# Prompt attention with its query tiles in the order 4, 5, 0, 1, 2, 3, 6, 7, and the search of the other masks in the blocks of the first two

### What is the reference?

```python
def dsa_attention(q, k_all, v_all, qi, ki_all, w_idx, q_pos, n_sel):
    ...
        admissible = key_chunk[None, :] <= (pb // CHUNK)[:, None]
        dots = jnp.einsum('bthd,bsd->bths', qib, ki_all, preferred_element_type=F32)
        score = jnp.einsum('bth,bths->bts', wb.astype(F32), jax.nn.relu(dots))
        score = jnp.where(admissible[None], score, -jnp.inf)
        sel_val, sel_idx = lax.top_k(score, n_sel)
        ...
        logits = jnp.einsum('btkgd,btskd->btkgs', qg, kg, preferred_element_type=F32) * scale
        logits = jnp.where(valid[:, :, None, None, :], logits, -jnp.inf)
        p = jax.nn.softmax(logits, axis=-1).astype(vg.dtype)
        o = jnp.einsum('btkgs,btskd->btkgd', p, vg)
```

### Which lines change?

The list of blocks, and with it that of the groups, takes the tiles in the order 4, 5, 0, 1, 2, 3, 6, 7. The query buffers and their waits go by a tile's turn instead of its number. The rest of the search is placed more densely: a sign step every 2 half-steps instead of every 3, a piece of the prompt's masks at each of the half-steps 1 to 12 instead of every other of 1 to 23, and the samples' finish at the half-steps 22 to 28 instead of every other of 56 to 68. So all of it stands in the sixteen blocks of tiles 4 and 5; before, it stood in the blocks of tiles 0, 1, 3 and 4. No operation is added or left out.

```diff
--- before.py
+++ after.py
@@ -2107,8 +2107,10 @@
     inv_rows, inv_of = idle("ap_inv_rows", [2 * GROUP, GROUP, P]), idle("ap_inv_of", [P, GROUP, P])
     sel_half = idle("ap_sel_half", [2 * GROUP, P])
     own_head = take("ap_own_head", [2 * GROUP, GROUP])
-    blocks = [(t, j) for t in range(PT) for j in range(QB)]
-    groups = [(t, p) for t in range(PT) for p in range(2)]
+    order = SEARCHED[1] + tuple(range(SEARCHED[1][0])) + SEARCHED[-1]
+    turn_of = {t: n for n, t in enumerate(order)}
+    blocks = [(t, j) for t in order for j in range(QB)]
+    groups = [(t, p) for t in order for p in range(2)]
 
 
     LAG, TAIL, AHEAD = 2, GROUP, QB - 2
@@ -2129,7 +2131,7 @@
     def value_parts(t, part):
         return [c for c in range(t + 1) if max(0, c - 1) == part]
 
-    SIGN_STEP, first_sample = 3, env["sample_steps"]
+    SIGN_STEP, first_sample = 2, env["sample_steps"]
     settled = SIGN_STEP * (BITS - first_sample)
 
     with ExitStack() as ctx:
@@ -2153,10 +2155,10 @@
         def _(sp):
             sp.dma_start(sel_half[:, :], io["sel_half"]).then_inc(consts_in, 16)
             sp.dma_start(own_head[:, :], io["own_head"]).then_inc(consts_in, 16)
-            for t in range(PT):
-                if t >= 2:
-                    sp.wait_ge(q_lo_set, QB * (t - 1))
-                sp.dma_start(q[:, t % 2], io["q_t"][:, :, t * P:(t + 1) * P].rearrange("j p t -> p j t")).then_inc(q_in[t % 2], 16)
+            for n, t in enumerate(order):
+                if n >= 2:
+                    sp.wait_ge(q_lo_set, QB * (n - 1))
+                sp.dma_start(q[:, n % 2], io["q_t"][:, :, t * P:(t + 1) * P].rearrange("j p t -> p j t")).then_inc(q_in[n % 2], 16)
             sp.wait_ge(mask_set, 1)
             sp.dma_start(io["mask_t"], mask_s[:, :]).then_inc(mask_out, 16)
             sp.wait_ge(maxed, searched + 2)
@@ -2170,7 +2172,7 @@
             pool.tensor_tensor(k_lo[:, :, 0:T_PROMPT], k_sb[:, :, 0:T_PROMPT], k_hi[:, :, :].bitcast(F32), ALU.subtract)
             for n, (t, j) in enumerate(blocks):
                 pool.wait_ge(q_hi_set, n + 1)
-                pool.tensor_tensor(q_lo[:, j], q[:, t % 2, j], q_hi[:, j].bitcast(F32), ALU.subtract).then_inc(q_lo_set, 1)
+                pool.tensor_tensor(q_lo[:, j], q[:, turn_of[t] % 2, j], q_hi[:, j].bitcast(F32), ALU.subtract).then_inc(q_lo_set, 1)
 
         @block.tensor
         def _(pe):
@@ -2244,10 +2246,10 @@
         def _(act):
             def split_q(n):
                 t, j = blocks[n]
-                act.wait_ge(q_in[t % 2], 16 * (t // 2 + 1))
-                if t:
+                act.wait_ge(q_in[turn_of[t] % 2], 16 * (turn_of[t] // 2 + 1))
+                if n >= QB:
                     act.wait_ge(qk_done, scores_up_to(n - QB))
-                act.activation(q_hi[:, j], q[:, t % 2, j], ACT.Copy).then_inc(q_hi_set, 1)
+                act.activation(q_hi[:, j], q[:, turn_of[t] % 2, j], ACT.Copy).then_inc(q_hi_set, 1)
 
             def copy_inv(u):
                 act.wait_ge(inv_done, u + 1)
@@ -2315,8 +2317,8 @@
                     search_p.finish_part(dve, score, mask_p[:, mask_at(t):mask_at(t + 1)], ties_p[:, 0:score.shape[1]], m, part - 2)
 
             PROMPT_PARTS = [(m, part) for m in range(2) for part in range(2 + Search.PARTS)]
-            finish_at = settled + 2 * len(PROMPT_PARTS) + 2
-            assert finish_at + 2 * FINISH_PARTS <= 2 * blocks.index((SEARCHED[-1][0], 0))
+            finish_at = max(settled, len(PROMPT_PARTS)) + 2
+            assert finish_at + FINISH_PARTS <= 2 * blocks.index((0, 0))
             dve.wait_ge(consts_in, 32)
 
             def maxima(n, c):
@@ -2369,12 +2371,10 @@
                     step, at = divmod(u, SIGN_STEP)
                     if at == SIGN_STEP - 1 and step < BITS - first_sample:
                         decide_samples(dve, env, first_sample + step)
-                    part, at = divmod(u - 1, 2)
-                    if at == 0 and 0 <= part < len(PROMPT_PARTS):
-                        finish_prompt(*PROMPT_PARTS[part])
-                    part, at = divmod(u - finish_at, 2)
-                    if at == 0 and 0 <= part < FINISH_PARTS:
-                        finish_samples(part)
+                    if 0 <= u - 1 < len(PROMPT_PARTS):
+                        finish_prompt(*PROMPT_PARTS[u - 1])
+                    if 0 <= u - finish_at < FINISH_PARTS:
+                        finish_samples(u - finish_at)
             dve.drain()
```

### What did one profiled run look like?

The page is one execution under the profiler, slowest core; times in us unless marked ns, Lnnn a source line. Parts: engine busy times, 40 slices in busy tenths (PEclk is TensorE's granted clock), DMA queues, the critical chain, the costliest instruction groups (busy, mean ns, idle before and its releaser), DMA issues. The chain is left out here.

```text
span 3555.5 us, 49756 instructions
## 1 busy us (share of the span) xinstructions
PE 3315.7 (93%) x19412; PEld 3006.1 (85%) x19412; DVE 2119.3 (60%) x3935; ACT 1168.3 (33%) x1961; POOL 242.2 (7%) x366
## 2 busy tenths in 40 slices
PE   5999999979999999999789958999899999999996
PEld 4999999979999999998645944556798999999996
DVE  5677777765555455556788666654425555555556
ACT  4443333341111111114348757774513111111112
POOL 3000000010000000001000011000020000000002
PEclk8999999979999999999669978999999999999998
DMA  2111111101111111112012210107611111111111
GB/s 95 43 44 49 43 44 48 43 22 54 36 42 42 42 48 42 36 44 92 14 36 77 96 45 19 38 18 242 228 44 39 42 42 48 42 36 42 48 36 68
DMA packets 58444, 196.40 MB, mean 55 GB/s; under 512 B 7080, under 2 KB 23472, under 8 KB 53616
## 3 DMA queue, kind: packets, MB, share of 16 engines
q1 hardware_dynamic: 54080, 172.64, 15.0%
q0 software_dynamic: 4144, 20.71, 1.5%
HBM read 170.84 MB, written 22.49 MB: 54 GB/s over the span
## 5 line engine op out<-in xcount | busy, mean ns | idle before, releaser
L292 PE MATMUL ff1lin<-ff1h_hi,ff1w_hi 128*128 128x384 f32 x1056 | 354.7, 336 | 7.0 <-DVE ff1w_lo L286 5.6
L292 PE MATMUL ff0lin<-ff0h_hi,ff0w_hi 128*128 128x384 f32 x1056 | 353.8, 335 | 4.4 <-DVE ff0w_lo L286 4.4
L293 PE MATMUL ff1lin<-ff1h_lo,ff1w_hi 128*128 128x384 f32 x1056 | 353.8, 335 | 0.0
L294 PE MATMUL ff1lin<-ff1h_hi,ff1w_lo 128*128 128x384 f32 x1056 | 353.8, 335 | 0.0
L293 PE MATMUL ff0lin<-ff0h_lo,ff0w_hi 128*128 128x384 f32 x1056 | 353.3, 335 | 0.0
L294 PE MATMUL ff0lin<-ff0h_hi,ff0w_lo 128*128 128x384 f32 x1056 | 353.2, 335 | 0.0
L292 PE MATMUL hg_lin<-hg_h_hi,hg_w_hi 128*128 128x384 f32 x768 | 266.3, 347 | 16.9 <-POOL hg_h_lo L165 15.4
L293 PE MATMUL hg_lin<-hg_h_lo,hg_w_hi 128*128 128x384 f32 x768 | 258.9, 337 | 0.0
L294 PE MATMUL hg_lin<-hg_h_hi,hg_w_lo 128*128 128x384 f32 x768 | 258.6, 337 | 0.0
L292 PEld LDWEIGHTS ff1lin<-ff1h_hi,ff1w_hi 128*128 128x128 f32 x1056 | 199.0, 188 | 8.9 <-DVE ff1w_lo L286 6.3
L1144 DVE TENSOR_TENSOR x<-x,ff1lin 128x384 f32<-128x384 f32 x264 | 141.8, 553 | 102.7 <-PE ff1lin L294 101.8
(11 more groups left out here) (428 smaller groups left out, 7475.3 us busy)
## 6 DMA issues: line engine op xcount, KB each, us to landing
ff_raw<-in_weights SPq DMA_DIRECT2D x132, 512.0 KB, 3.6
hg_raw<-in_weights SPq DMA_DIRECT2D x40, 512.0 KB, 3.6
as_keys<-in_cache_k SPq DMA_DIRECT2D x16, 1024.0 KB, 5.5
as_vals<-in_cache_v SPq DMA_DIRECT2D x8, 2048.0 KB, 10.3
se_keys<-in_cache_ki SPq DMA_DIRECT2D x8, 1024.0 KB, 4.9
pb_raw<-in_weights SPq DMA_DIRECT2D x12, 512.0 KB, 3.6
x<-in_x SPq DMA_DIRECT2D x3, 1536.0 KB, 7.5
x_keep<-x POOLq DMA_DIRECT2D x1, 4608.0 KB, 18.6
```

The source lines that it names most:

```text
L292: pe.matmul(out, w_hi, x_hi, start=start, stop=False)
L293: pe.matmul(out, w_hi, x_lo, start=False, stop=False)
L294: return pe.matmul(out, w_lo, x_hi, start=False, stop=stop)
```

### What were the times without the change?

| | |
|---|---|
| time, median of 3 runs | 3559.93 us (3559.32 to 3561.26) |
| profiled execution: its time | 3557.32 us |
| profiled execution: its span | 3555.5 us |
| PE busy | 3315.7 us (93%) |
| PE weight load busy | 3006.1 us (85%) |
| DVE busy | 2119.3 us (60%) |
| ACT busy | 1168.3 us (33%) |
| POOL busy | 242.2 us (7%) |

### What was predicted before the run?

It took DVE as the limit in tiles 4 and 5 with the search, at 93 us. Minus 40 us removed plus 33 added gave 7 us less: 3553 us, 8 in 10 between 3536 and 3570.

### What happened to the run time?

The kernel needs nearly the same time, 0.30% more.

The kernel after the change took 3570.72 us (median of 10 runs, 3566.00 to 3578.33) against 3559.62 us before (10 runs beside them): 1.0030 times as long, 95% interval 1.0021 to 1.0038. It is 11 us slower. Its profiled execution spans 3567.5 us; that of before spanned 3555.5.

The account below looks back on a forecast made before the run.

Parts of the forecast that it names:

- the 33 us: Tiles 4 and 5: time the moved search adds, 29 to 35 us, from 103 to 109 us against 74 undisturbed.
- Removed, 40 us: Old search places: about 25 us saved in tiles 0 and 1, 15 more in seven blocks with the samples' finish.
- The 25: Tiles 0 and 1: estimated search cost, from 59.3 us measured against 34 us estimated without search.
- the line through the mean paces of later blocks: Paces of 3.07 and 4.63 us a block, continued down to tiles 0 and 1 as 2.1 us a block.
- Tiles 4 and 5 at 103 to 109 us with the search: Sixteen blocks: DVE the limit with 93 us, about 47 own and 46 search, packed at 85 to 90%.
- Tiles 4 and 5 at 74 us undisturbed: Sixteen blocks without search: 74 us, with DVE doing about 47 us of it and ACT 54.
- The order by itself, put at nothing: Prompt attention: the forecast sum held only search removed and added, with no term for the tile order.
- The other side: Tiles 4 and 5: denser pieces starve PE, 71 busy us become over 125, about 3571 us; slower by over 0.2%: 0.21.

### Why was the prediction wrong?

The prediction was 3553 us, 7 us faster: 40 us of search removed from tiles 0, 1, 3 and 4, and 33 us added in tiles 4 and 5, where it counted on idle time of DVE. The kernel became 11 us slower, 3570.72 us, just past the upper bound of 3570. The step that failed is the 33 us: in the new order the search added 44.5 us, 40.6 of them in tiles 4 and 5.

**The main cause is the density of the mask pieces on DVE.** The change does the twelve pieces that finish the prompt's masks in six and a half blocks instead of twelve. In the new order with the old, looser spacing the kernel took 3563.80 us, 1.0007 times before (0.9997 to 1.0016), no measurable loss. With only those pieces made dense it took 3568.93 us, 1.0026 times (1.0015 to 1.0037). With the same density but all pieces moved behind each block's maximum it was 1.0022 (1.0013 to 1.0032). With one piece a block, even between the two parts of the maximum, it was 1.0004 (0.9994 to 1.0014). So it is how many pieces fall into a block, not where in the block they stand, and not the signs: sign steps every 2 half-steps alone gave 0.9995 (0.9986 to 1.0005).

The density explains the loss. That the gain failed as well has another reason: the search was no cheaper in large tiles. Up to the end of tile 6 it cost 36.5 us in the old order as it was, and in the new order 38.4 us with the old spacing and 34.1 with the signs closer; placed densely it cost 42.7 us in the old order and 44.5 in the new. Each of these is read from one trace.

**What the traces show of it.** In tile 4, one piece a block (with the closer signs) makes 43.71 us, and two pieces a block, behind the maximum, 53.66. That is 9.95 us more for 8.8 us more of DVE work (33.16 and 41.98 us busy), while ACT does nearly the same (39.25 and 40.11). The waits of the exponent on ACT for a maximum from DVE rise from 1.3 to 9.0 us, which is most of it. Against no search at all (29.98 us, DVE busy 19.04, ACT 22.57) even one piece a block costs 13.7 us; there ACT, with 16.7 us more to do than without the search, is the fullest engine, so that price is not DVE's alone. In the first half of tile 5 the work was cheaper: with the looser pieces DVE was busy 7.2 us longer there than with the pairs (20.14 against 12.94 us), and the stretch took only 2.1 us longer (24.26 against 22.17; 18.84 without search). Dense placing keeps the work in tile 4 and leaves the cheaper stretch unused: over those twelve blocks 75.8 against 68.0 us, and 75.6 in the changed kernel. Whether pairs would cost as much later in the phase was not tried. The Trainium skill (PSUM — Partial Sum Buffer, Engine vs sequencer instructions) says that VectorE's queue is strict FIFO. The trace agrees: in tile 4 of the changed kernel a 0.29 us part of a maximum stands behind a 2.02 us scan of a mask piece, whose result it does not read.

**Step by step.**

- *Removed, 40 us: nearly right.* Leaving the search out of the old order showed 21.3 us in tiles 0 and 1 (predicted 25) and 15.2 at the samples' finish (predicted 15), 36.5 in all. The 25 was partly luck. It took tiles 0 and 1 at 34 us without search, 2.1 a block, from the line through the mean paces of later blocks, 3.07 and 4.63 us; worked through, that line gives about 1.8 a block, 29 us. Measured, they take 38.0 us at the start of the phase.
- *Tiles 4 and 5 at 103 to 109 us with the search: 108.8, but by luck.* It was to be 93 us of DVE work at 85 to 90%. DVE was busy 85.4 us there, at 78%: less work, packed worse.
- *Tiles 4 and 5 at 74 us undisturbed: wrong, and with it the 33 us.* It was the pace of the middle of the phase. As the first sixteen blocks of the phase, without search, they take 68.2 us. So the search adds 40.6 us there and not 33. Another 3.6 us came in the first half of tile 2, which took 14.89 us at a clock of 0.66 instead of 11.29 at 1.00, although no search stands in it. With 0.3 in the rest the search costs 44.5 us in the new order, 8.0 more than in the old.
- *The order by itself, put at nothing: right in the time.* Without the search, old and new order took 3524.44 and 3524.45 us (2.1 us apart to the end of tile 6 in their traces). Single tiles did move: tiles 0 and 1 take 38.0 us at the start of the phase and 48.2 behind tile 5, since they then carry the last products of tile 5, and tile 4 (30.0 against 33.0) and tile 6 (36.9 against 42.0) give most of it back.
- *The other side, named as 3571 us by denser pieces that starve the PE near half clock: the time came, its mechanism only in part.* The clock was lower: in tile 4 the PE was busy 39.52 of 52.93 us at 0.60, against 27.39 of 29.98 at 0.87 without search. But the PE was to need over 125 us for the sixteen blocks, and it was busy 81.8 of 108.8, so by its busy time it was not the limit. How the loss divides between DVE's queue and the slower PE was not tried.

The sum in the traces, to the end of tile 6: 8.0 of search and 2.1 of order are the 10.1 us between 249.5 and 239.3. The forecast was 7 us less: of the 17.1 us between the two, 11.5 lie in the search added in the new order (44.5 for 33), 3.5 in the search removed (36.5 for 40) and 2.1 in the order. In the old order the dense placing took 3565.68 us, 1.0016 times before (1.0007 to 1.0026): dense is slower there too.

### What carries over to other kernels?

Idle time of an engine over a stretch is no room for side work when the engines pass blocks to each other in order: count the work that falls into one block against the slack of that block. In tile 4 here, a second piece in a block added 8.8 us of DVE work and made the tile 9.95 us longer. Spread side work as thin as its deadline allows before looking for a better home for it. Price a new order of tiles by leaving the side work out of both orders: the pipeline's fill and the carry between tiles of unlike size move time from tile to tile, and a sum of steady paces mistakes that for a gain.

### What did the runs show of the hardware?

The clock stayed low under a busy PE. Busy time by stretch in the kernel after, in the first half of tile 2:

```profile
2258.00:2260.00 2.00, 1.98 (x10) 1.24 (x10) 1.32 (x6) 1.87 (x9) 0.23 (x1) 0.50 0.00 0
...
2264.00:2266.00 2.00, 2.00 (x6) 0.58 (x6) 0.65 (x3) 0.00 (x0) 0.00 (x0) 0.50 0.76 207
...
2268.00:2270.00 2.00, 1.82 (x14) 1.16 (x13) 1.78 (x6) 1.82 (x6) 0.45 (x1) 1.00 0.00 0
```

The PE was busy 1.98 of 2 us at 2258, and 2.00 of 2 at 2264, at half clock (1.2 GHz); at 2268 it had the full 2.4 GHz. The ends of matmuls are modelled in this profile, so a busy PE can hold waits. The same blocks without search ran at 1.00 throughout, behind a half tile with the same length and the same clock; the two half tiles, without search first:

```profile
2205.09:2218.15 13.06, 12.40 (x53) 5.93 (x55) 5.64 (x27) 7.80 (x29) 1.83 (x4) 0.61 0.00 1
2243.74:2256.80 13.06, 12.15 (x51) 5.79 (x51) 5.65 (x27) 7.80 (x29) 1.83 (x5) 0.61 0.00 1
```

The Trainium skill (TensorE: Matmul & The Clock Gate, What's actually happening) says that the default state is throttled and that activity releases it; that the clock rises again under work, to 1.00 at 2268 us, agrees; what decided between the two traces is open. The old order with the dense placing had the same: 15.13 us at 0.66 in that half tile, against 11.27 at 1.00 without search.
